# A one-core hybrid decoder layer: VectorE work moved from the solve's levels into the scan, x's tiles turned ahead of the parameters, more matmul fill beside the last head

## The chip, the cores and the metric

The kernel runs on one core of one Trainium2 chip. The core has TensorE for matmuls (PE in the profile, PEld for its weight loads), VectorE (DVE), ScalarE (ACT), GpSimd (POOL), and a queue on SyncE (SP) that issues most DMA transfers. Each engine works through its own instructions in order and waits on semaphores that the others raise. The metric is device microseconds (us) from launch to end, lower is better, as the median of several runs.

## The reference, cut to what matters

One layer on 512 tokens with 1024 channels, all in float32. Its first part, which the change concerns, is:

```
h = rmsnorm(x, attn_norm)
proj = h @ w_in            # columns: qa ka va | qb kb vb zb | bb ab | gates g0 g1
oa = diff_attention(...)   # 8 heads, two softmaxes each, causal, T5 bias
qb, kb, vb = silu(causal_dwconv(qb|kb|vb, conv_b))
decay = exp(where(tril, g[i] - g[j], -inf))
A = eye + where(strict, (k_beta k^T) * decay, 0)
u, w = triangular_solve(A, [v_beta, k_beta * exp(g)])
# scan over chunks: v_new = u - w @ state ; o = q e^g @ state + a @ v_new ; state = ...
ob = rmsnorm(o) * silu(zb)
mixed = sigmoid(g0) * (oa @ w_br_a) + sigmoid(g1) * (ob @ w_br_b)
x = x + mixed @ w_out
```

A gated MLP with a causal convolution of width 3 and a gated per-layer embedding follow, each with its own norm and residual; the change does not touch them.

## The kernel before, in words

Channels lie on the 128 partitions and the 512 tokens along the free side; a weight chunk is 1024 x 128. Float32 products are made of three matmuls: a weight is split into a high and a low half, so are the activations, and `gemm` (L493) issues high x high, low x high and high x low for each of 8 rows of 128 channels. Such a group of three is a **step**; a chunk has 8. SP loads chunks into four slots (`load`, L339), GpSimd makes the high half with a CAST (L447) and the low half with four subtractions (L432), and may start on a chunk when the product of the chunk four before it is done.

**Start.** SP fetches x in four tiles of 128 tokens, the constants and the first weights. ScalarE sums the squares of each tile and forms its factor (L898 to L902), VectorE scales the tile (`scaled`, L1286), TensorE turns it into PSUM (L539), ScalarE writes the normed high half `hn_hi` (L906, with the norm's gain, which lies in the turned parameters `pt`), VectorE the low half `hn_lo` (L1300). TensorE turns the parameters (L529 to L531) and makes `line`, the T5 bias by distance (L534). VectorE copies `pt` and `line`; SP writes `line` to memory and reads it back skewed as `slope` (L355, L358); TensorE flips `slope` into the bias with four matmuls (L554), after the first chunk (`ba`) and before the second (`qa`).

**Head turns.** Then come one lead turn (attention of head 0 only), turns 0 to 6, in which TensorE does the delta rule of head h, the attention of head a = h + 1 and the projections of heads ahead, and a last turn 7 with the delta rule alone. Each turn has an early part, six **levels** (n = 1 to 6) that solve the triangular system by doubling, and a **scan** over four blocks t. In a level TensorE makes a product from `xi` (L673), ScalarE copies it (`ui`), TensorE makes the next from `xt` (L685) and VectorE subtracts it (`xi`, L1485) and turns it (`xt`, L1488). In the scan block t needs `ks` (L718), VectorE's rest (L1534), `v_mm` (L722), VectorE's `vnew` (L1538), `kv` (L727) and the new `state` (L1546). The attention's softmax of row block i goes score (L597), bias and minimum on VectorE (`maxima`, L1356, L1361), exponential on ScalarE (L958), `combine` on VectorE (L1371 to L1373), turn on TensorE (`turn_w`, L604). TensorE's order is written by hand: between these dependent products it does steps of the gemms queued as fill, as many at each place as the tables `STEPS...` say (early, first and second half of each level, scan as (a, b, c) per block, late).

VectorE's other work of head a is spread over the levels: the convolutions of qb, kb, vb (three operations each), `finish_silu` (the product with the sigmoid), `decay` (four operations L1422 that write `dec` from the row of sums `crow`), and `finish_ob`, the last product of the head before. `crow` is fetched by SP (`rows_of`, L367) in the midst of the weight loads, and SP waits there until `decay` of the head before has read the old one.

**After the heads.** The mixing chunks follow (gate, gate, branch, branch per round). In turn 7 the fill is two rounds, eight chunks, of which the branch chunks need the low halves of `o_a` (`low_a`, L1581), one per step. Then ScalarE and VectorE split `o_b` in halves (L1156, L1611).

## Time and profile before

| What | us |
|---|---|
| Median of 3 runs (lowest to highest) | 1233.89 (1231.87 to 1234.51) |
| The profiled execution | 1233.11 |
| Its span, first to last instruction | 1231.3 |
| What lies around the span | 1.8 |
| PE busy in the span | 1193.0 |
| DVE, POOL, ACT busy | 689.6, 622.6, 538.4 |

TensorE is the busiest engine by far, and its busy time is modelled: matmuls overlap, so a busy row does not say that the engine runs at its peak. What can be read is where it sat idle (the brackets in the timeline, with the engine that released it), and how far apart the starts of like matmuls lie. A busy share of another engine says nothing by itself; what counts is whether TensorE waits for it at that place. In the 40 slices of the page the granted clock of TensorE is full but for the first, one around 60 to 90 us, and the last.

### The profile page before, as it was taken

The numbers are of one execution on the slowest core, as the hardware profiler recorded it, in microseconds if no ns is written. First come the engines' busy times: TensorE is split into PE (matmuls) and PEld (weight loads), VectorE is DVE, ScalarE is ACT, GpSimd is POOL, SyncE is SP. The second block draws the span as 40 slices with busy tenths as digits, with TensorE's granted clock in tenths as the row PEclk, the third lists the DMA queues.
The fourth block names the chain that finished last, engine by engine and source line by source line (L and its number), as shares of the span: only waits on it lengthen the run. The fifth ranks groups of instructions, "written<-read, shape, count | busy, mean of one in ns | idle before, by whom it ended". The sixth has DMA issues, their size and how long they took to land.

```text
span 1231.3 us, 19049 instructions
## 1 busy us (share of the span) xinstructions
PE 1193.0 (97%) x6526; PEld 933.2 (76%) x6526; DVE 689.6 (56%) x1157; ACT 538.4 (44%) x923; POOL 622.6 (51%) x766
## 2 busy tenths in 40 slices
PE   5989999999999999999999999999999999999998
PEld 3766776767676777766787888888888888888886
DVE  4276668685858586778340233446677723651534
ACT  4254554555454545456232212454444422432542
POOL 5643454445343453444563654466656664574552
PEclk9989999999999999999999999999999999999999
DMA  8231212221212113211222362333332342332223
GB/s 254 74 99 53 61 52 61 69 60 53 61 52 76 54 35 78 69 52 52 65 75 84 86 187 68 93 97 88 117 103 86 101 120 71 100 102 86 66 85 89
DMA packets 192404, 102.66 MB, mean 83 GB/s; under 512 B 3798, under 2 KB 191177, under 8 KB 192329
## 3 DMA queue, kind: packets, MB, share of 16 engines
q1 hardware_dynamic: 191948, 101.55, 28.9%
q8 instruction: 42, 0.69, 0.2%
q14 instruction: 33, 0.27, 0.1%
q10 hardware_dynamic: 381, 0.15, 0.0%
HBM read 99.57 MB, written 2.13 MB: 83 GB/s over the span
## 4 chain that ended last, share of the span: by engine, by line
PE 82%; DVE 9%; ACT 5%; issue 1%; DMA 1%; SPq 0%; DVEq 0%; ACTq 0%
PE bank L493 68%; PE bank L597 2%; PE bank L673 2%; PE bank L685 2%; PE bank L611 1%; ACT junk_k L1039 1%; PE bank L604 1%; DVE qb L1402 1%; ACT silu L976 1%; PE bank L643 1%; DVE ct L1415 1%; ACT silu L977 1%; DMA tab<-in_rel_bias 1%; DVE first_x L1439 1%; DVE oa_lo L1581 1%
## 5 line engine op out<-in xcount | busy, mean ns | idle before, releaser
L432 POOL TENSOR_TENSOR w_lo<-w_raw,w_hi 128x256 fp32r<-128x256 f32 x692 | 548.5, 826 | 259.4 <-ACT w_hi L875 253.7
L493 PE MATMUL bank<-hn_hi,w_hi 128*128 128x512 f32 x1000 | 423.6, 424 | 1.0 <-DVE o_a L1588 1.0
L493 PE MATMUL bank<-hn_hi,w_lo 128*128 128x512 f32 x1000 | 391.9, 392 | 0.0
L493 PE MATMUL bank<-hn_lo,w_hi 128*128 128x512 f32 x1000 | 391.2, 391 | 0.0
L447 POOL CAST w_hi<-w_raw 128x1024 fp32r<-128x1024 f32 x70 | 74.1, 1059 | 332.7 <-PE bank L493 319.9
L493 PEld LDWEIGHTS bank<-hn_hi,w_hi 128*128 128x128 f32 x1000 | 188.4, 188 | 49.7 <-issue 12.5
L493 PEld LDWEIGHTS bank<-hn_hi,w_lo 128*128 128x128 f32 x1000 | 188.0, 188 | 40.9
L493 PEld LDWEIGHTS bank<-hn_lo,w_hi 128*128 128x128 f32 x1000 | 188.9, 189 | 36.7 <-issue 6.5
L875 ACT ACTIVATE w_hi<-w_raw 128x1024 fp32r<-128x1024 f32 x111 | 117.9, 1062 | 76.7 <-PE bank L493 68.7
L1690 DVE SCALAR_TENSOR_TENSOR u<-vr,pt,u 128x511 f32<-128x511 f32 x88 | 89.3, 1015 | 8.0 <-DVE vr L1684 0.3
L1684 DVE TENSOR_TENSOR vr<-bank,rs 128x512 f32<-128x512 f32 x44 | 30.4, 691 | 72.3 <-PE bank L493 67.2
L493 PE MATMUL bank<-fa_hi,w_hi 128*128 128x512 f32 x176 | 68.5, 389 | 0.0
L493 PE MATMUL bank<-fa_lo,w_hi 128*128 128x512 f32 x176 | 68.5, 389 | 0.0
L493 PE MATMUL bank<-fa_hi,w_lo 128*128 128x512 f32 x176 | 68.5, 389 | 0.0
L1207 ACT ACTIVATE u<-vr,pt 128x512 f32<-128x512 f32 x44 | 35.9, 817 | 38.4 <-DVEq L1685 37.6
L1071 ACT ACTIVATE ui<-bank 128x256 f32<-128x256 f32 (+1 forms) x48 | 18.4, 384 | 62.2 <-PE bank L673 55.9
L1724 DVE TENSOR_TENSOR x<-x,bank 128x512 f32 x16 | 11.0, 687 | 61.2 <-PE bank L493 60.5
L964 ACT ACTIVATE wT<-bank 128x128 f32<-128x128 f32 (+3 forms) x32 | 14.0, 438 | 67.4 <-PE bank L604 67.4
L958 ACT ACTIVATE pr<-bank,ast 128x128 f32<-128x128 f32 (+3 forms) x64 | 33.8, 528 | 20.4 <-DVE ast L1361 18.4
L1212 ACT ACTIVATE fa_hi<-tn 128x512 fp32r<-128x512 f32 x22 | 13.9, 633 | 65.6 <-DVE tn L1702 65.6
L673 PEld LDWEIGHTS bank<-xi,ct 64*64 64x64 f32 x640 | 22.0, 134 | 24.7 <-issue 14.2
L1627 DVE TENSOR_TENSOR sg<-sg,bank 128x512 f32<-128x512 f32 x8 | 5.5, 687 | 62.8 <-PE bank L493 62.8
(277 smaller groups left out, 1769.8 us busy)
## 6 DMA issues: line engine op xcount, KB each, us to landing
w_raw<-in_w_in SPq DMA_DIRECT2D x73, 512.0 KB, 3.8
w_raw<-in_w_up SPq DMA_DIRECT2D x44, 512.0 KB, 3.8
w_raw<-in_w_down SPq DMA_DIRECT2D x16, 512.0 KB, 4.1
w_raw<-in_w_br_a SPq DMA_DIRECT2D x8, 512.0 KB, 4.1
w_raw<-in_w_br_b SPq DMA_DIRECT2D x8, 512.0 KB, 4.1
w_raw<-in_w_out SPq DMA_DIRECT2D x8, 512.0 KB, 4.2
w_raw<-in_w_ple_gate SPq DMA_DIRECT2D x8, 512.0 KB, 4.2
w_raw<-in_w_down SPq DMA_DIRECT2D x8, 384.0 KB, 3.4
```

Of the source, the lines that this page charges most:

```text
L432: ins = pool.tensor_tensor(wlo[c.slot][:, ks, :], raw[c.slot][:, ks, :], whi[c.slot][:, ks, :].bitcast(F32), ALU.subtract)
L447: pool.tensor_copy(whi[c.slot][:, :, :], raw[c.slot][:, :, :]).then_inc(high_ready, 1)
L493: mm = pe.matmul(acc, w[c.slot][:, i, :], xx[:, x0 + i, :], start=(i == 0 and n == 0), stop=last)
L597: mm = pe.matmul(bank[3 + j][:, 0:(i + 1) * P], qa[s, i * P:(i + 1) * P], ka[s, 0:(i + 1) * P], start=True, stop=True)
L673: mm = pe.matmul(packed(7, 0, t, q), ct[n % 2][q, t, :], xi[q, t, :], start=True, stop=True)
L685: mm = pe.matmul(packed(5, 0, t, q), xt[q, t, :], ui[q, t, :], start=True, stop=True)
L875: done(nc.scalar.activation(whi[c.slot][:, :, :], raw[c.slot][:, :, :], ACT.Copy), high_ready, c.number + 1)
L958: done(nc.scalar.activation(pr[j][:, 0:w], bank[3 + j][:, 0:w], ACT.Exp, bias=ast[:, 2 + j:3 + j], scale=-1.0, accum_out=ast[:, 4 + j:5 + j]),
L1071: done(nc.scalar.activation(ui[q, :, :], packed(7, part=q), ACT.Copy), "ui", h * (NL - 1) + n)
L1207: done(nc.scalar.activation(u[:, :], v[:, :], ACT.Identity, bias=col(PA_FBIAS + q * KF, f), scale=col(PA_TAP[2] + q * KF, f)), "u_made", 2 ...
L1684: done(V.tensor_tensor(v[:, :], bank[c.bank][:, :], rs[:, :], ALU.mult), bank_free[c.bank], c.uses + 1)
L1690: link(V.scalar_tensor_tensor(out=u[:, back:], in0=v[:, 0:T - back], scalar=col(PA_TAP[j] + q * KF, f), in1=u[:, back:], op0=ALU.mult, op1 ...
```

## The change

The start turns x's tiles as they come, and the parameters before the last tile, into bank 0; `line` is made after x, and VectorE copies it between the second and the third `hn_lo`. In the turns, `finish_silu` of qb, `finish_ob` and `decay` leave the levels and join the scan's side list, which VectorE works off one by one after each `vnew` and each `state`; ScalarE's square of qb, the norm of k and the exponential of `dec` move to the scan accordingly, and the count `b_silu` now counts kb first. In turn 6 a step moves from level 6 to the scan. The last turn's fill grows by two chunks and its steps are dealt out anew; what is left of the fill runs on around the last sum of `o_b`. The halves of `o_b` are made later, the low ones in two lots between mixing products.

```diff
-STEPS_LAST = ((5, 2, 2, 2, 2), (3,) * 6, (3, 3, 3, 3, 3, 2), (2, (1, 1), (1, 1, 2), (1, 1, 1), (1, 1, 1)), (0, 0))
+STEPS_LAST = ((7, 2, 2, 3, 3), (3,) * 6, (4, 3, 3, 3, 3, 3), (3, (1, 1), (1, 1, 2), (1, 2, 2), (1, 2, 2)), (0, 0))
...
+            for t in range(NT):
+                if t == NT - 1:
+                    pe.wait_ge(sem("params_in"), 16 * 13)
...
+            pe.wait_ge(sem("lines_in"), 16 * 2)
+            pe.wait_ge(sem("tab_set"), 1)
+            pe.matmul(bank[6][0:H, 0:LINE], tab[:, :], hot[:, :], start=True, stop=True).then_inc(sem("line_mm"), 1)
...
+            fill += [gemm(stream.mix_a.at(q, 2), hn_hi, hn_lo) for q in range(2)]
+            f = turn(H - 1, None, fill, attention=False, more_a=False, steps=STEPS_LAST)
             f.step(1)
             ob_sum(H - 1)
             f.rest()
-            run(gemm(stream.mix_a.at(1, 2), hn_hi, hn_lo))
...
-                            square_q(a)
                         if n == 4:
-                            act.wait_ge(sem("rows_read"), a + 1)
-                            done(nc.scalar.activation(dec[:, :, :], dec[:, :, :], ACT.Exp), "dec", a + 1)
                             keep_w(a, 2)
...
-                    silu_exp(a, 2)
+                    square_q(a)
+                    k_norm(a)
                     act.wait_ge(sem("a_out"), a + 1)
                     done(nc.scalar.activation(pr[1][:, :], bank[3][:, :], ACT.Square), "oa_sq", a + 1)
-                    k_norm(a)
+                    silu_exp(a, 2)
                     if delta and more_a:
                         gate_z(h, at("zb"), attention)
+                    act.wait_ge(sem("rows_read"), a + 1)
+                    done(nc.scalar.activation(dec[:, :, :], dec[:, :, :], ACT.Exp), "dec", a + 1)
...
             for c in range(KD):
+                if c == 2:
+                    dve.wait_ge(sem("line_mm"), 1)
+                    done(V.tensor_copy(line[:, :], bank[6][0:H, 0:LINE]), "line_ready", 1)
...
                             maxima(a, 2)
-                            steps(finish_silu(a, 0))
                     if n == 3 and attention:
-                        decay(a)
                         combine(a, 2)
...
-                    side = conv(a, 2, at("vb"))
+                    side = finish_silu(a, 0) + conv(a, 2, at("vb"))
+                    if h > 0:
+                        side = side + [lambda: finish_ob(h - 1)]
+                    side = side + [lambda: decay(a)]
```

TensorE's order at the start, before (L529 to L531 are the parameters, L534 `line`, L539 x's tiles of 6 channel rows, L545 the other two rows):

```order
L529 MATMUL bank<-sq,prow 128x124
L530 MATMUL bank<-sq,prow 128x88
L531 MATMUL bank<-sq,prow 128x88
L534 MATMUL bank<-hot,tab 8x384
L539 MATMUL bank<-sq,x_tok 128x128 x24
L545 MATMUL bank<-sq,x_tok 128x128 x8
```

and in the changed kernel:

```order
L537 MATMUL bank<-sq,x_tok 128x128 x18
L531 MATMUL bank<-sq,prow 128x124
L532 MATMUL bank<-sq,prow 128x88
L533 MATMUL bank<-sq,prow 128x88
L537 MATMUL bank<-sq,x_tok 128x128 x6
L542 MATMUL bank<-hot,tab 8x384
L546 MATMUL bank<-sq,x_tok 128x128 x8
```

Three of the four tiles now stand ahead of the parameters, and `line` behind all four.

VectorE's order in levels 2 and 3 of a turn, before (`vbt` is the turned v, `bank<-bank,bias` and `ast` the third softmax block, `qb<-qb,silu` is `finish_silu`, `dec` is `decay`):

```order
L1502 TENSOR_TENSOR vbt<-bank,kroot 128x512
L1356 TENSOR_TENSOR bank<-bank,bias 128x256 x2
L1361 TENSOR_REDUCE ast<-bank 128x1 x2
L1402 TENSOR_TENSOR qb<-qb,silu 128x512
L1415 TENSOR_TENSOR ct<-lt,sq 128x256
L1485 TENSOR_TENSOR xi<-xi,bank 128x256
L1488 STREAM_TRANSPOSE xt<-xi 128x256
L1422 SCALAR_TENSOR_TENSOR dec<-crow,gates,sq 128x128 x4
L1371 RECIPROCAL ast<-ast 128x2
```

and in the changed kernel:

```order
L1505 TENSOR_TENSOR vbt<-bank,kroot 128x512
L1359 TENSOR_TENSOR bank<-bank,bias 128x256 x2
L1364 TENSOR_REDUCE ast<-bank 128x1 x2
L1418 TENSOR_TENSOR ct<-lt,sq 128x256
L1488 TENSOR_TENSOR xi<-xi,bank 128x256
L1491 STREAM_TRANSPOSE xt<-xi 128x256
L1374 RECIPROCAL ast<-ast 128x2
```

The product ahead of `xi` and the four operations behind `xt` are gone from here. They stand in the scan, whose blocks t = 2 and 3 read like this before, from the rest of block 2 on:

```order
L1534 SCALAR_TENSOR_TENSOR vbt<-bank,gates,vbt 128x128
L1538 TENSOR_SCALAR vbt<-bank 128x128
L1546 SCALAR_TENSOR_TENSOR state<-state,egl,bank 128x128
L1534 SCALAR_TENSOR_TENSOR vbt<-bank,gates,vbt 128x128
L1538 TENSOR_SCALAR vbt<-bank 128x128
```

and in the changed kernel (turns 1 to 6):

```order
L1538 SCALAR_TENSOR_TENSOR vbt<-bank,gates,vbt 128x128
L1542 TENSOR_SCALAR vbt<-bank 128x128
L1447 TENSOR_TENSOR o_b<-o_b,sqo 128x512
L1550 SCALAR_TENSOR_TENSOR state<-state,egl,bank 128x128
L1425 SCALAR_TENSOR_TENSOR dec<-crow,gates,sq 128x128 x4
L1538 SCALAR_TENSOR_TENSOR vbt<-bank,gates,vbt 128x128
L1542 TENSOR_SCALAR vbt<-bank 128x128
```

`finish_ob` now stands ahead of block 2's state and `decay` between it and the rest of block 3.

## Rows read from the trace of the kernel before

**Rows 1.** Waits of TensorE: who for whom, us in total, times, longest.

```profile
PE bank L673 <- DVE xi L1485: 7.5, 8, 1.5
```

**Rows 2.** Timeline of the start: start us, us, engine, line, operation, tiles, count.

```profile
13.09 0.20 ACT L902 ACTIVATE sm<-sm 128x1 f32<-128x1 f32 x1
15.36 0.55 DVE L1295 COPY line<-bank 8x384 f32<-8x384 f32 x1 [1.35 <-PE bank L534]
18.86 1.41 ACT L906 ACTIVATE hn_hi<-bank,pt 128x512 fp32r<-128x512 f32 x2 [5.58 <-PE bank L539]
18.95 0.36 SPq L358 DMA_DIRECT2D slope<-bias_line  x1
19.66 6.25 DVE L1300 SCALAR_TENSOR_TENSOR hn_lo<-bank,pt,hn_hi 128x512 fp32r<-128x512 f32 x8 [1.49 <-ACT hn_hi L906]
27.22 1.88 PE L554 MATMUL bank<-slope,sq 128*128 128x512 f32 x4
31.48 0.80 PE L493 MATMUL bank<-hn_hi,w_hi 128*128 128x512 f32 x1
```

**Rows 3.** DMA issues: KB each, median us from issue to landing.

```profile
slope<-bias_line SPq DMA_DIRECT2D x1, 1024.0 KB, 5.5
```

**Rows 4.** Timeline of the lead turn; brackets are idle time and releaser.

```profile
64.47 1.05 DVE L1372 TENSOR_SCALAR pr<-pr,ast,sm 128x256 f32<-128x256 f32 x1
71.77 0.58 ACT L958 ACTIVATE pr<-bank,ast 128x384 f32<-128x384 f32 x1
71.86 3.29 DVE L1422 SCALAR_TENSOR_TENSOR dec<-crow,gates,sq 128x128 f32<-128x128 f32 x4
76.66 0.90 PE L604 MATMUL bank<-sq,pr 128*128 128x128 f32 x3 [3.16 <-DVE pr L1373]
100.92 1.13 PE L567 MATMUL bank<-sqr,sq 128*128 128x512 f32 x2 [2.09 <-ACT sqr L915]
```

**Rows 5.** Lead turn by stretches: length, busy us (instructions) by engine, clock, DMA.

```profile
75.70:82.60 6.90, 5.94 (x14) 3.36 (x15) 4.78 (x9) 2.64 (x5) 0.03 (x1) 0.51 0.67 173
82.60:89.50 6.90, 6.90 (x38) 5.76 (x37) 5.64 (x8) 3.93 (x8) 4.37 (x5) 0.99 0.06 17
```

**Rows 6.** Timeline of turn 3, levels 3 and 4, then scan.

```profile
325.91 1.11 DVE L1402 TENSOR_TENSOR qb<-qb,silu 128x512 f32<-128x512 f32 x1
328.50 0.68 PE L673 MATMUL bank<-xi,ct 64*64 64x64 f32 x16 [0.86 <-DVE xi L1485]
328.87 1.14 DVE L1422 SCALAR_TENSOR_TENSOR dec<-crow,gates,sq 128x128 f32<-128x128 f32 x4
355.10 0.35 DVE L1546 SCALAR_TENSOR_TENSOR state<-state,egl,bank 128x128 f32<-128x128 f32 x1 [0.65 <-PE bank L727]
356.05 1.04 POOL L447 CAST w_hi<-w_raw 128x1024 fp32r<-128x1024 f32 x1 [7.51 <-PE bank L493]
357.10 0.35 DVE L1534 SCALAR_TENSOR_TENSOR vbt<-bank,gates,vbt 128x128 f32<-128x128 f32 x1 [1.65 <-PE bank L718]
357.75 0.38 PE L722 MATMUL bank<-vbt,xf 128*128 128x128 f32 x2
```

**Rows 7.** Timeline of POOL: first chunk whose load stands behind the row fetch.

```profile
370.57 1.04 POOL L447 CAST w_hi<-w_raw 128x1024 fp32r<-128x1024 f32 x1 [1.46 <-PE bank L493]
```

**Rows 8.** Timeline of turn 6's scan, turn 7's beginning and end.

```profile
552.86 0.49 PE L718 MATMUL bank<-state,kb 128*128 128x128 f32 x2 [0.56 <-DVE state L1546]
564.94 1.16 PE L652 MATMUL bank<-qb,kb 128*128 128x128 f32 x8 [1.08 <-DVE o_b L1566]
571.95 6.73 DVE L1581 TENSOR_TENSOR oa_lo<-o_a,oa_hi 128x512 fp32r<-128x512 f32 x6
580.14 0.68 PE L673 MATMUL bank<-xi,ct 64*64 64x64 f32 x16 [1.50 <-DVE xi L1485]
580.51 1.57 DVE L1581 TENSOR_TENSOR oa_lo<-o_a,oa_hi 128x512 fp32r<-128x512 f32 x2
622.99 0.69 DVE L1568 SCALAR_TENSOR_TENSOR sqo<-sqb,sqo 128x512 f32<-128x512 f32 x1
```

More of the change, by code:

```diff
@@ L742, in turn @@
                         qk_sum(h + 2, n, at(name))
-                f.rest()
+                if attention:
+                    f.rest()
+                return f
             def fill_of(seg, names, h=0):
@@ L760, in _ @@
                          for q in range(2)]
-            turn(H - 1, None, fill, attention=False, more_a=False, steps=STEPS_LAST)
-            f = Fill(gemm(stream.mix_a.at(0, 2), hn_hi, hn_lo))
+            fill += [gemm(stream.mix_a.at(q, 2), hn_hi, hn_lo) for q in range(2)]
+            f = turn(H - 1, None, fill, attention=False, more_a=False, steps=STEPS_LAST)
             f.step(1)
@@ L1119, in turn @@
                         gate_z(h, at("zb"), attention)
-                if more_a:
+                if more_a and delta:
                     prep_r(h + 2, 0, at("qa"))
                     prep_qk(h + 2, 1, at("ka"))
+                if more_a and not delta:
+                    prep_qk(h + 2, 1, at("ka"))
+                    prep_r(h + 2, 0, at("qa"))
                 if delta:
@@ L1150, in _ @@
             ob_r(H - 1)
-            act.wait_ge(sem("ob_done"), H + 1)
-            act.wait_ge(sem("ga_used"), 4)
-            for k in range(H):
-                done(nc.scalar.activation(ob_hi[:, k, :], o_b[:, k, :], ACT.Copy), "o_high", H + k + 1)
             def mix(seg, n, made, used, ahead, own=2):
@@ L1170, in mix @@
                     high(seg.at(q + 3, n))
+            act.wait_ge(sem("ga_used"), 4)
             mix(stream.mix_a, 2, "ga_made", "ga_used", 0, own=0)
+            act.wait_ge(sem("ob_done"), H + 1)
+            for k in range(H):
+                done(nc.scalar.activation(ob_hi[:, k, :], o_b[:, k, :], ACT.Copy), "o_high", H + k + 1)
             with act.Fori(3, KD // 2) as n:
@@ L1402, in end @@
                     done(V.tensor_tensor(y[:, :], y[:, :], silu[n % 2][:, :], ALU.mult), *(
[L1403 removed]
+                        ("b_silu", h * 2 + (2 - n)) if n < 2 else ("vb_ready", h + 1)))
                 return [end]
@@ L1515, in turn @@
                         combine(a, 3)
-                    if n == 6 and h > 0:
+                    if n == 6 and h > 0 and not attention:
                         finish_ob(h - 1)
@@ L1607, in _, with low_b @@
             mix_a(3, stream.mix_a.at(3, 1), sqr[1])
-            for k in range(H):
-                dve.wait_ge(sem("o_high"), H + k + 1)
-                done(V.tensor_tensor(ob_lo[:, k, :], o_b[:, k, :], ob_hi[:, k, :].bitcast(F32), ALU.subtract),
-                     "o_split", H + k + 1)
-            def mix_a_turn(n):
-                for q in range(2):
-                    mix_a(n * 2 + (4 + q), stream.mix_a.at(2 + q, n + 2), sg[q])
-            LINKS[mix_a_turn] = 0
-            loop(KD // 2 - 2, mix_a_turn)
+            def low_b(chunks):
+                for k in chunks:
+                    dve.wait_ge(sem("o_high"), H + k + 1)
+                    done(V.tensor_tensor(ob_lo[:, k, :], o_b[:, k, :], ob_hi[:, k, :].bitcast(F32), ALU.subtract),
+                         "o_split", H + k + 1)
+            for k in range(4, KD):
+                mix_a(k, stream.mix_a.at(2 + k % 2, k // 2), sg[k % 2])
+                if k in (5, 6):
+                    low_b(range(4 * k - 20, 4 * k - 16))
             def mix_b_turn(n):
```

36 lines of the change are left out of this document (13 added, 23 removed).

## The prediction, made before the changed kernel was run

> **What bounds the kernel now.** I read the waits of TensorE first, then its timeline for brackets, since only its idle time and its slow stretches can be won: nothing in the change removes a matmul. The view of waits [rows 1] names one wait that comes back: the product from `xi` (L673) waits for VectorE eight times, 7.5 us in all. Seven are alike, one a turn, 0.86 us at level 3 [rows 6]; the eighth, 1.50 us, is in turn 7 [rows 8]. The other losses are single: the start, where the first product on `qa` begins at 31.48 [rows 2]; the lead turn, with idle times of 3.16 and 2.09 us [rows 4] and, after the first, a clock of about 0.5 [rows 5]; and four places in turns 6 and 7 [rows 8]. A bracket counts from the modelled end of the last matmul; the next could have started slightly sooner, so that 0.86 is worth some 0.93 in starts.
>
> **Turns 0 to 6, level 3: what goes.** `xi` is late because VectorE first does `finish_silu` of qb, 1.11 us from 325.91, and the next `ct`; TensorE then starts at 328.50 [rows 6]. The change takes the 1.11 us out, so `xi` is ready about 1.1 us sooner, 0.2 ahead of TensorE's own pace. I find no later place in the levels that is short: `decay` (1.14 us) leaves too. Gain 0.93 x 7 = 6.5 us.
>
> **What comes back in the scan.** Block 2's state runs from 355.10 to 355.45, block 3's rest starts at 357.10 and TensorE takes its result at 357.75 [rows 6]: it is done at 357.45, 0.3 us ahead. In turns 1 to 5 `finish_ob` now stands ahead of that state, in the 0.65 us for which VectorE waited there [rows 6]; at about 0.7 us (as large as `sqo`'s 0.69 [rows 8]) it moves the state's end to 355.55. Then `decay`. Alone its four operations take 1.14 us [rows 6], to 356.7: free. But GpSimd begins a CAST of 1.04 us at 356.05 [rows 6], and beside GpSimd the same four took 3.29 us in the lead turn [rows 4], 0.82 each. Two would be done before the CAST, the third at about 357.1, the fourth at 357.9; the rest of block 3 is then done at 358.35 instead of 357.45, and TensorE starts 0.65 us late. Bounds: nothing (no slowing) and 1.5 (all four at 0.82). I take 0.65, as the CAST starts in the middle. Turn 0 has no `finish_ob`, its `decay` lies ahead of block 2's state and ends before the CAST; in turn 6 the fill has no chunk that ends there, so no CAST starts. Sum of the turns: 0.93 + 5 x 0.28 + 0.93 = **3.3 us gained** (from -1.0 to 6.5).
>
> The Trainium skill (SBUF — State Buffer, section Who interferes with whom) speaks against this place: a VectorE instruction with two SBUF inputs and a GpSimd instruction that reads SBUF exclude each other, and the second waits until the first has ended. The trace agrees in kind, 3.29 against 1.14 us for the same four operations [rows 4, 6]. By that rule alone the fourth would also wait for a whole subtraction behind the CAST; as an estimate from that page the loss would be some 0.85 us a turn, 1.0 us in all on top of the sum.
>
> **Lead turn.** Its third turn of weights (L604) starts at 76.66 after 3.16 us of idle time, because `combine` of block 2 stands behind `decay`, which begins at 71.86 and takes 3.29 us [rows 4]. With `decay` gone `combine` waits for ScalarE's second exponential, ended at 72.35 [rows 4]. It has three operations, 1.3 us alone and up to 2.4 beside GpSimd (a scale of only 256 columns took 1.05 there [rows 4]); with the slow ones it is done at 74.9 and TensorE idles 1.4 us instead of 3.16: 1.7 us gained. The clock: it fell within that gap, and in the 6.9 us from 75.70 TensorE got 14 matmuls done where the next 6.9 us hold 38 [rows 5]; 5.9 us of work at half speed cost 3.0. A gap of 2.09 us did not lower the clock [rows 4], so 1.4 should not: 3.0 gained. Behind that the chain is VectorE's and ScalarE's again, and TensorE gets 0.5 us of new waits before the fourth turn of weights, since it arrives sooner than `combine`. At 100.92 it waits 2.09 us for the square of `ka_raw` [rows 4]; ScalarE now makes that before the factor of `qa`, 1.35 us sooner in its order, but behind the moved square, norm and `dec`: about 1.1 us of waiting remain, and 0.5 more goes before the next turn's scores. Sum 1.7 + 3.0 - 0.5 + 1.0 - 0.5 = **4.7 us gained**, from 3.5 (clock regained late) to 6.3 (`combine` at its own speed).
>
> **Start.** The last tile's factor is ready at 13.29 [rows 2]. Scaled beside GpSimd (about 1.1 us), turned (1.3 at the half clock) and with `pt` copied (0.9, beside the turning), the first `hn_hi` starts near 15.6 instead of 18.86 and the first `hn_lo` near 16.4 instead of 19.66; the chain of eight runs at 0.78 us each [rows 2]. The `ba` product, over at 27.22 before, is over near 24.0. But `line` moves from 15.36 to behind two `hn_lo`, about 18.0, and everything on SP's queue behind it with it: the store, `slope` (issued at 18.95 before, near 21.5 now; 5.5 us to land [rows 3], so near 27.0) and the lead turn's loads, which have time. Before, `slope` lay 2.7 us ahead of its use at 27.22; now TensorE waits for it some 2.8 us. The bias takes 4.26 us before (27.22 to 31.48 [rows 2]), about 3.7 after, as VectorE is free to copy it. `qa` then starts near 30.8: 0.7 us gained, if the clock holds. A gap of 2.8 us lies between 2.09, which left the clock, and 3.16, which lowered it [rows 4, 5], and nearer the second: I take it that it falls, at half the lead turn's price, 1.5 us. **0.8 us lost** (from 2.3 lost at the full price to 0.7 gained).
>
> **Turn 6.** The step moved to the scan stands where TensorE waits 0.56 us for the state at 552.86 [rows 8]; level 6 doesn't need it. **0.6 gained** (0 to 0.7).
>
> **Turn 7.** Two more steps cover the 1.08 us at 564.94; and the 1.50 at 580.14 [rows 8] should go. But the fill then runs into the first branch chunk's later steps, which need `oa_lo`: six done at 578.68, the last two at 582.08, since they stand behind level 1 on VectorE [rows 8]. By its new order TensorE needs the eighth before the turn of vb and level 2, so it waits there instead. Before, five steps at 0.69 (three matmuls some 0.23 apart) and two products at 0.73 took it from 580.14 to 585.0, the eighth step done; after, that step ends near 582.8, with the vb turn and the two products, 1.9 us, still to do. 0.4 gained, up to 1.1 where GpSimd's slowing shifts off `oa_lo`; I take 0.6. At the end only three steps instead of four stand between the last product and the sum of `o_b`, which needs `sqo`, done at 623.68 [rows 8]: 0.4 lost. The two chunks themselves are work that is done anyway; the later halves of `o_b` have over 10 us of slack. **0.2 gained** (-0.4 to 1.1).
>
> **Sum.** 3.3 + 4.7 - 0.8 + 0.6 + 0.2 = 8.0 us. The profiled execution took 1233.11, 0.8 less than the median of 1233.89; 8.0 off both gives 1225.1 and **1225.9** for the median.
>
> **The rivals.** *The scan takes `decay` without loss and the start keeps its clock:* 3.2 + 1.5 and perhaps 1 in the lead turn more, 1219 to 1222. For it: everything is off the path when GpSimd is idle. Against: the CAST's start lies inside. *The stall only changes places:* `decay` slowed from the first operation, 1.5 us in five turns, and the clock's full price: 4.3 + 1.5 less, 1230 to 1232, no change that counts. By the skill's rule as estimated above, with all else as summed, 1226.9. *Slower: SP's queue.* `crow` may only be fetched behind `decay`, today at 330.0, now near 358, and four weight loads queue behind it. GpSimd needs the first of these at 370.57 [rows 7]; fetch and two loads take 8 to 10 us, so it comes 3 us or more ahead, and TensorE needs that chunk as the fourth of the next turn, some 15 us later still. Only if the loads came over 20 us late would TensorE wait; it would take 1.6 us in each of seven turns to eat the 8 and end at 1237. Nothing in the trace shows such landings.
>
> **How the numbers follow.** My forecast, 1222 to 1229.5, 0.62; clean scan and clock, 0.18; change of places, 0.14; slower by SP's queue or something like it, 0.06. The range 1219.5 to 1230.5 leaves out the end of the first rival, most of the second and the third. A measurement tells about 0.2%, 2.5 us, from no change: faster (below 1231.4) 0.90, same 0.06, slower 0.04.
>
> **What would show it.** Right: no bracket at L673 in turns 0 to 6; brackets of 0.3 to 0.8 at block 3's `v_mm` in turns 1 to 5 with `decay` at 2 us or more; full clock at 60 to 90 us; a bracket of 2 to 3 us before the bias at the start, released by `slope`. Wrong: a bracket at GpSimd's CAST released by a DMA in the turns, `decay` at 1.14 us there, or the lead turn's clock still low.

## The result, and where the time went

The changed kernel takes 1222.46 us as a median (1222.02 to 1223.24) where the kernel before takes 1233.89, a ratio of 0.9913 with a 95% interval from 0.9900 to 0.9926. That is 11.4 us faster; 8.0 were predicted, and 1222.46 lies inside the predicted range of 1219.5 to 1230.5, and 0.5 us inside the lower end of the forecast proper, 1222 to 1229.5. The two profiled executions, 1233.11 and 1222.66 us, have spans of 1231.3 and 1220.9 us, so 10.4 us have to be found between the two traces. Starts read in the two timelines divide them:

| Stretch | before | after | gained | predicted |
|---|---|---|---|---|
| Start, to the first product on `qa` | 31.48 | 28.71 | 2.77 | -0.8 |
| Lead turn, from its first score to turn 0's | 50.05 | 45.35 | 4.70 | 4.7 |
| Turns 0 to 6, from there to turn 6's last `v_mm` | 453.80 | 450.45 | 3.35 | 3.9 |
| Turn 7 and mixing, from there to the first product on `mixed` | 198.18 | 198.59 | -0.41 | 0.2 |
| All that follows | 474.93 | 474.95 | 0.0 | 0.0 |

Between the first two rows lie 22.9 us in both traces, from `qa` to the first score. So the total is larger than predicted because of the start; the turns and the end brought 1.2 us less than their terms. The lead turn fits to a tenth of a microsecond, and still its explanation did not survive the experiments as it was written.

### The profile page after: what moved, and what is told of

Read it like the earlier page. It is cut to its first block, busy times and chain, and to the rows that moved or that the text cites. A ratio compares the mean times of both kernels' runs of the same rounds, so it can differ in the third digit from the quotient of the medians.

```text
span 1220.9 us, 19031 instructions
## 1 busy us (share of the span) xinstructions
PE 1195.5 (98%) x6526; PEld 931.7 (76%) x6526; DVE 682.4 (56%) x1157; ACT 538.4 (44%) x923; POOL 617.8 (51%) x766
## 4 chain that ended last, share of the span: by engine, by line
PE 90%; DVE 6%; ACT 3%; issue 1%; DMA 1%; ACTq 0%; DVEq 0%
PE bank L493 74%; PE bank L686 2%; PE bank L674 2%; PE bank L598 2%; PE bank L612 1%; PE bank L568 1%; DVE dec L1425 1%; PE bank L605 1%; DVE oa_lo L1585 1%; PE bank L644 1%; PE bank L723 1%; PE bank L627 1%; PE bank L653 1%; PE bank L731 1%; DMA slope<-bias_line 0%
## 5 line engine op out<-in xcount | busy, mean ns | idle before, releaser
L1488 DVE TENSOR_TENSOR xi<-xi,bank 128x256 f32<-128x256 f32 x40 | 16.9, 421 | 41.9 <-PE bank L686 40.7
```

## The profile after

The view of TensorE's waits of the changed kernel (who for whom, us in total, times, longest), cut to the rows that bear on the change:

```profile
PE bank L723 <- DVE vbt L1538: 2.4, 4, 0.6
PE bank L605 <- DVE pr L1376: 1.8, 3, 1.2
PE bank L493 <- DVE oa_lo L1585: 1.7, 2, 1.6
PE bank L568 <- ACT sqr L917: 1.1, 2, 0.8
PE bank L598 <- DVE ka L1349: 1.1, 3, 0.4
PE bank L627 <- DVE sqo L1572: 0.4, 1, 0.4
PE bank L555 <- DMA slope<-bias_line: 0.4, 1, 0.4
```

The eight waits at the product from `xi` [rows 1] are gone. Four waits at block 3's `v_mm` (L723) stand there instead, and `oa_lo` and `sqo` (both turn 7) are new. `slope` costs 0.35 us in this execution, not the 2.8 of the prediction.

The start, from the timelines of SP and TensorE, first the store of `line` before, then the changed kernel:

```profile
15.93 0.30 SPq L355 DMA_DIRECT2D bias_line<-line  x1
```

```profile
18.21 0.30 SPq L355 DMA_DIRECT2D bias_line<-line  x1
19.61 0.36 SPq L358 DMA_DIRECT2D slope<-bias_line  x1
25.31 3.96 PE L555 MATMUL bank<-slope,sq 128*128 128x512 f32 x8 [0.35 <-DMA slope<-bias_line]
28.71 0.79 PE L493 MATMUL bank<-hn_hi,w_hi 128*128 128x512 f32 x1
```

The copy of `line` starts at 17.64, near the predicted 18.0, and its store leaves at 18.21. But `slope` follows 1.4 us later, not 3.0 as before, where the store left at 15.93 and `slope` at 18.95 [rows 2].

The lead turn after (VectorE, then TensorE), which answers to [rows 4], and behind it the fourth turn of weights of the kernel before:

```profile
70.00 0.93 DVE L1375 TENSOR_SCALAR pr<-pr,ast,sm 128x384 f32<-128x384 f32 x1
71.98 0.55 PE L605 MATMUL bank<-sq,pr 128*128 128x128 f32 x3 [1.22 <-DVE pr L1376]
80.71 0.66 PE L605 MATMUL bank<-sq,pr 128*128 128x128 f32 x4 [0.27 <-DVE pr L1376]
93.30 1.12 PE L568 MATMUL bank<-sqr,sq 128*128 128x512 f32 x2 [0.84 <-ACT sqr L917]
```

```profile
87.69 0.60 PE L604 MATMUL bank<-sq,pr 128*128 128x128 f32 x4
```

The wait before the third turn of weights is 1.22 us (predicted 1.4, before 3.16), the one before the sum of `ka_raw`'s squares 0.84 (predicted 1.1, before 2.09). The granted clock is 1.00 throughout: from 71.98 to 80.71 are 8.73 us, where the same stretch took 11.03 before (76.66 to 87.69).

Block 2 and 3 of turn 3's scan after (VectorE, GpSimd, TensorE), which answers to [rows 6], and `decay` in turn 5, where no CAST starts beside it:

```profile
344.98 0.69 DVE L1447 TENSOR_TENSOR o_b<-o_b,sqo 128x512 f32<-128x512 f32 x1
345.70 0.35 DVE L1550 SCALAR_TENSOR_TENSOR state<-state,egl,bank 128x128 f32<-128x128 f32 x1
346.09 2.48 DVE L1425 SCALAR_TENSOR_TENSOR dec<-crow,gates,sq 128x128 f32<-128x128 f32 x4
346.55 1.05 POOL L447 CAST w_hi<-w_raw 128x1024 fp32r<-128x1024 f32 x1 [7.56 <-PE bank L493]
348.60 0.35 DVE L1538 SCALAR_TENSOR_TENSOR vbt<-bank,gates,vbt 128x128 f32<-128x128 f32 x1
349.01 0.49 PE L723 MATMUL bank<-vbt,xf 128*128 128x128 f32 x2 [0.59 <-DVE vbt L1538]
479.40 1.14 DVE L1425 SCALAR_TENSOR_TENSOR dec<-crow,gates,sq 128x128 f32<-128x128 f32 x4
```

`decay` takes 2.48 us where the CAST starts inside it and 1.14 where none does. Turns 1 to 4 show the 2.48 and the bracket, turns 0, 5 and 6 neither.

Turn 7 after (VectorE, then TensorE), which answers to [rows 8]: the two old waits, 1.08 and 1.50 us, are gone, and two new ones stand there.

```profile
560.82 7.12 DVE L1585 TENSOR_TENSOR oa_lo<-o_a,oa_hi 128x512 fp32r<-128x512 f32 x6
570.54 0.50 PE L493 MATMUL bank<-oa_hi,w_hi 128*128 128x512 f32 x1 [1.58 <-DVE oa_lo L1585]
619.59 1.13 PE L627 MATMUL bank<-sqo,sq 128*128 128x512 f32 x2 [0.38 <-DVE sqo L1572]
```

## The experiments

Each kernel ran beside the kernel before, whose median lay between 1232.6 and 1233.4 us in these series; the changed kernel's 1222.46 us is the value to compare with, taken beside a 1233.89. Medians of two series can thus differ by some 1 us for no reason of the kernels. Where a median is too coarse, the stretch in the trace is given.

### The start

**Old start put back** into the changed kernel: TensorE's and VectorE's pieces of the start as in the kernel before (VectorE's part is shown).

```diff
-            for t in range(NT):
-                scaled(t)
+            scaled(0)
+            scaled(1)
             dve.wait_ge(sem("params_T"), 1)
...
+            dve.wait_ge(sem("line_mm"), 1)
+            done(V.tensor_copy(line[:, :], bank[6][0:H, 0:LINE]), "line_ready", 1)
+            scaled(2)
+            scaled(3)
```

> The changed kernel with the start of the kernel before put back: parameters and bias line turned first, x's tiles behind them, the line copied ahead of the last two scaled tiles. Reading of the changed kernel's trace: its start is worth 2.8 us, since the first product on qa begins at 28.71 us there and at 31.48 before. Then this kernel takes 1222.5 + 2.8 = 1225.3 us, qa begins at 31.4 to 31.6, and every turn behind it is as in the changed kernel. Rival, the prediction's own term: the start loses 0.8 us, so that putting the old one back gives 1221.7. Second rival, the head start is eaten later by the weight loads: 1222.5.

Measured: 1225.14 us, ratio to before 0.9937 [0.9921, 0.9954], 2.7 us slower than the changed kernel, with the first product on `qa` at 31.18. The start's gain is real and nothing eats it later; the term of -0.8 is refuted.

Why it is a gain shows at the store of `line`. The start put back, SP's timeline; then the kernel before and the changed kernel by stretches of a microsecond while the store is under way (the last two columns are the DMA engines' busy share and GB/s):

```profile
15.56 0.30 SPq L355 DMA_DIRECT2D bias_line<-line  x1
18.73 0.36 SPq L358 DMA_DIRECT2D slope<-bias_line  x1
```

```profile
16.00:17.00 1.00, 1.00 (x7) 1.00 (x6) 1.00 (x1) 0.00 (x0) 1.00 (x2) 1.00 1.17 314
```

```profile
18.00:19.00 1.00, 1.00 (x7) 1.00 (x6) 0.93 (x2) 0.93 (x3) 1.00 (x2) 1.00 0.06 14
```

With the old start the store takes 3.2 us (3.0 in the kernel before); it is issued while weight loads move 314 GB/s and is over when they are: in the kernel before the DMA share falls to 0.12 by 18.6, and `slope` is issued at 18.95. The changed kernel issues the store when the loads are done, and it takes 1.4. Issued 2.3 us later, the store was over only 0.7 us later.

**The line three, and two, low halves later:**

```diff
-                if c == 2:
+                if c == 5:
                     dve.wait_ge(sem("line_mm"), 1)
```

> The changed kernel with the copy of the bias line three low halves later (between the fifth and the sixth). Its store then starts near 20.6 us instead of 18.21, with the DMA engines idle. Theory A: store to slope's issue takes 1.4 us as in the changed kernel, since the 3.0 us of the kernel before came from weight loads that were still landing; slope lands near 27.6, TensorE waits about 2.6 us before the bias instead of 0.35, and a wait of that length leaves its clock at full: 2.3 us lost, 1224.8 us. Rival B, the step of the prediction: the clock falls behind such a wait, 1.5 to 3.0 us more, 1226.3 to 1227.8. Rival C: the store takes 3 us by itself whenever it is issued; slope lands near 29.2, the wait is 4.2 us, 1226.4 us or more.

Measured: 1227.28 us (1224.97 to 1227.86), ratio 0.9948 [0.9932, 0.9965]. SP and TensorE, and the stretch behind (the clock is the third number from the end):

```profile
20.90 0.30 SPq L355 DMA_DIRECT2D bias_line<-line  x1
22.30 0.36 SPq L358 DMA_DIRECT2D slope<-bias_line  x1
27.96 6.32 PE L555 MATMUL bank<-slope,sq 128*128 128x512 f32 x8 [3.71 <-DMA slope<-bias_line]
```

```profile
28.00:33.70 5.70, 5.70 (x8) 2.26 (x9) 1.55 (x3) 0.00 (x0) 4.72 (x7) 0.54 1.19 299
```

The store again takes 1.4 us, so rival C falls. The wait is 3.71 us, not theory A's 2.6, since the `ba` product is over at 24.25, 0.7 us sooner than in the changed kernel's profiled execution, and `slope` comes 0.4 later than I had worked out. Behind it the clock is at the lower of its two levels, 1.2 GHz, nearly to the first product on `qa`: from the first bias matmul to there are 5.76 us instead of 3.40. The step "the clock falls" (rival B) was right in kind; its price is 2.4 us here.

With `c == 4` instead:

> The changed kernel with the copy of the bias line two low halves later (between the fourth and the fifth), a step between the changed kernel (0.35 to 1.3 us of waiting before the bias) and the run with three (3.7 us, clock at half behind it in the profile; three of four executions near 1227.5, one at 1225.0). The store is issued near 19.8 us, slope lands near 26.9, TensorE waits 2.3 to 2.6 us, close to the 2.8 that the prediction expected of the changed kernel. Theory: the clock falls in some executions only, so their times fall into two groups, near 1224.0 (only the wait) and near 1225.5 to 1226.5. Rival A, the step of the prediction as it stands: every execution falls, 1225.5 us or more. Rival B: the clock always holds, as it did behind the 2.09 us of the lead turn before: all near 1224.0 us.

Measured: 1224.45 us, ratio 0.9932 [0.9915, 0.9949]; the executions took 1224.09, 1224.42, 1224.48 and 1226.95, with mean granted clocks of 0.998, 0.999, 0.997 and 0.995. In the profiled one (1224.09) the wait is 1.63 us, shorter than expected, because `ba` was over only at 25.31, and the clock is full behind it. One execution of four is 2.5 us longer, at the lowest mean clock of the four. That its clock fell at this place is likely but was not seen, since that execution has no timeline.

**How much the start varies by itself.** Nine profiled kernels, the changed one among them, have this start. In them `ba` is over between 23.95 and 26.10, and `qa` begins between 28.61 and 29.36. Where `ba` is over near 24.0, TensorE waits 1.2 to 1.3 us for `slope` and loses nothing by it, as in the kernel of the swap below, where `qa` begins at 28.71 as well:

```profile
25.31 3.96 PE L555 MATMUL bank<-slope,sq 128*128 128x512 f32 x8 [1.34 <-DMA slope<-bias_line]
```

With `ba` over at 24.0, the wait of the kernel with `c == 4` would be some 2.9 us (an estimate: 26.94 less 24.0).

### The lead turn

**`decay` back in level 3 of the lead turn, alone:**

```diff
                     if n == 3 and attention:
+                        if not delta:
+                            decay(a)
                         combine(a, 2)
...
-                    side = side + [lambda: decay(a)]
+                    if delta:
+                        side = side + [lambda: decay(a)]
```

> The changed kernel with the four operations of the decay back in level 3, in the lead turn alone. Theory: they stand ahead of combine of block 2 again, take about 3.3 us beside GpSimd, TensorE idles about 3.2 us before its third turn of weights, and its clock falls for some 7 us behind that: the lead turn gives back its 4.7 us, or 4.2 to 4.7 since the other moves stay, 1226.7 to 1227.2 us. Rival: the low clock of the kernel before had another cause than that idle time, for example the heavy DMA traffic at that place; then only the idle time comes back, 1.8 us, 1224.3 us, with the clock at full. Second rival: neither, since other work on VectorE covers it: 1222.5.

Measured: 1222.79 us (1222.65 to 1223.06), ratio 0.9919 [0.9902, 0.9935]. The theory, which is the prediction's, fell: nothing comes back. VectorE and TensorE:

```profile
67.97 1.94 DVE L1425 SCALAR_TENSOR_TENSOR dec<-crow,gates,sq 128x128 f32<-128x128 f32 x4
71.86 0.55 PE L605 MATMUL bank<-sq,pr 128*128 128x128 f32 x3 [1.22 <-DVE pr L1376]
```

`decay` begins right behind the maxima and is over at 69.91, 0.3 us behind the exponential that `combine` waits for anyway; `combine`'s scale then takes 0.66 us instead of 0.93, and TensorE's wait is the same 1.22. What had held it until 71.86 [rows 4] was the operation ahead of it, the product with qb's sigmoid.

**That product back too, and that product alone** (the first is shown; the counts of `b_silu` in the lead turn, which go back with it, are cut):

```diff
                             maxima(a, 2)
+                            if not delta:
+                                steps(finish_silu(a, 0))
                     if n == 3 and attention:
+                        if not delta:
+                            decay(a)
                         combine(a, 2)
...
-                    side = finish_silu(a, 0) + conv(a, 2, at("vb"))
+                    side = conv(a, 2, at("vb"))
+                    if delta:
+                        side = finish_silu(a, 0) + side
...
-                    side = side + [lambda: decay(a)]
+                    if delta:
+                        side = side + [lambda: decay(a)]
```

> The changed kernel with both the product with qb's sigmoid (finish_silu, level 2) and decay (level 3) back in their old places, in the lead turn alone. With decay alone put back the time stayed (1222.8 us): decay began right behind the maxima, at 67.97, and was over at 69.91, when combine could begin anyway. Theory: it is the pair that costs, since the product waits for ScalarE's sigmoid (about 68.3) and decay then begins beside GpSimd's CAST; combine is over near 73.9, TensorE idles some 3.1 us before its third turn of weights and its clock falls for some 7 us: 4.2 to 4.9 us lost, 1226.7 to 1227.4 us. Rival: the gain of the lead turn comes from ScalarE's new order (square, norm and exponential of the decay moved behind), which stays as changed here: 1222.5 us. Second rival: the wait comes back but the clock holds: 1224.3 us.

> The changed kernel with the product with qb's sigmoid alone back in level 2 of the lead turn, decay left in the scan. Theory of the pair: the product waits for the sigmoid until about 68.3, takes 0.7 to 1.1 us and is over before ScalarE's second exponential (69.6), which combine needs anyway: nothing lost, 1222.5 us (up to 0.3 more). Rival: the product, standing behind a wait for ScalarE, is the whole cause: 1226.7 to 1227.4 us.

Measured: with both 1225.78 us (ratio 0.9945 [0.9928, 0.9962]), with the product alone 1223.25 us (0.9925 [0.9909, 0.9942]). The 0.8 us of the second above the changed kernel are mostly not the lead turn's: `qa` begins 0.45 us later in its profiled execution, and from there to turn 0's product of qb and kb it takes 71.75 us against 71.68. With both, VectorE and TensorE, then the five microseconds behind (clock third from the end):

```profile
68.45 0.69 DVE L1405 TENSOR_TENSOR qb<-qb,silu 128x512 f32<-128x512 f32 x1 [0.33 <-ACT silu L979]
69.18 3.29 DVE L1425 SCALAR_TENSOR_TENSOR dec<-crow,gates,sq 128x128 f32<-128x128 f32 x4
73.97 0.55 PE L605 MATMUL bank<-sq,pr 128*128 128x128 f32 x3 [3.15 <-DVE pr L1376]
```

```profile
75.00:80.00 5.00, 5.00 (x16) 2.59 (x15) 3.58 (x7) 2.33 (x5) 0.00 (x0) 0.69 0.84 220
```

The wait of the kernel before is back to a hundredth (3.15 against 3.16 us), `decay` takes its 3.29 us, and the clock falls. It is the pair that costs: the product's wait for ScalarE pushes `decay` beside GpSimd, and either one alone fits ahead of `combine`. The loss is 3.1 us (from `qa` to that product of turn 0: 28.74 to 103.49 against 28.71 to 100.39), 1.9 of it the longer wait; what the clock took is 1.4 us (9.87 against 8.73 us to the fourth turn of weights, which in the changed kernel holds 0.27 of waiting). That is less than the 4.2 to 4.9 us expected, since the same sum gives 2.6 us for the clock of the kernel before.

**ScalarE's old order at the end of the lead turn:**

```diff
-                if more_a and delta:
+                if more_a:
                     prep_r(h + 2, 0, at("qa"))
                     prep_qk(h + 2, 1, at("ka"))
-                if more_a and not delta:
-                    prep_qk(h + 2, 1, at("ka"))
-                    prep_r(h + 2, 0, at("qa"))
```

> The changed kernel with ScalarE's order at the end of the lead turn as before: the factor of qa ahead of the copy and square of ka_raw. Theory: the lead turn's 4.7 us are 3.1 to 3.3 from VectorE's pair (put back: 1225.8 us) and the rest from this order, as ScalarE then makes the square of ka_raw 1.3 us later and is the bound there: 1.0 to 1.3 us lost, 1223.5 to 1223.8 us, with a wait of about 2 us before the sum of ka_raw's squares instead of 0.84. Rival: ScalarE's total work ahead of the scores is the bound whatever its order; the wait moves and 1222.5 us stays.

Measured: 1225.51 us (1225.02 to 1225.91), ratio 0.9934 [0.9917, 0.9951], 3.1 us slower, where the theory had 1.0 to 1.3. TensorE and the stretch behind:

```profile
94.66 2.07 PE L568 MATMUL bank<-sqr,sq 128*128 128x512 f32 x2 [2.23 <-ACT sqr L917]
```

```profile
95.00:100.00 5.00, 5.00 (x17) 3.02 (x17) 0.84 (x2) 1.85 (x3) 0.49 (x1) 0.72 0.42 108
```

The wait is 2.23 us, as expected, but the clock falls behind it; the two matmuls take 2.07 us instead of 1.12, and from there to turn 0's scores it is 4.64 us instead of 3.61, of which 0.41 was a wait. So the two parts do not add up to 4.7: put back one at a time they cost 3.1 and 2.4 us in the profiled stretch, since each brings a fall of the clock of its own, where the kernel before had only one: behind its 2.09 us the two matmuls took 1.13 [rows 4].

### The scan

**`decay` ahead of `finish_ob`:**

```diff
-                    side = finish_silu(a, 0) + conv(a, 2, at("vb"))
+                    side = finish_silu(a, 0) + conv(a, 2, at("vb")) + [lambda: decay(a)]
                     if h > 0:
                         side = side + [lambda: finish_ob(h - 1)]
-                    side = side + [lambda: decay(a)]
```

> The changed kernel with decay and finish_ob exchanged in the scan's list: decay ahead of block 2's state, finish_ob behind it. Theory: decay's four operations are long (2.48 us against 1.14) only because GpSimd's CAST begins beside them; ahead of the state they end before the CAST, take 1.14 us, and the single operation of finish_ob (0.69 us) beside the CAST is short enough, so that the four waits of 0.6 us at block 3's product go. That is 4 x 0.6 to 4 x 0.88 us: 1219.0 to 1220.1 us. Rival: whatever stands last in the list is late because the list itself is too long for the scan; the waits stay at 0.6 us: 1222.5 us. Second rival: finish_ob waits for the whole CAST (1.04 us) and then takes 0.69, which leaves a wait of about 0.3 in each: 1221.0 to 1221.5 us.

Measured: 1218.67 us (1218.62 to 1219.53), ratio 0.9887 [0.9870, 0.9903]: 3.8 us faster than the changed kernel by moving one line. VectorE, GpSimd and TensorE in turn 3:

```profile
343.25 1.14 DVE L1425 SCALAR_TENSOR_TENSOR dec<-crow,gates,sq 128x128 f32<-128x128 f32 x4
344.81 0.69 DVE L1447 TENSOR_TENSOR o_b<-o_b,sqo 128x512 f32<-128x512 f32 x1
344.82 1.58 POOL L447 CAST w_hi<-w_raw 128x1024 fp32r<-128x1024 f32 x1 [7.57 <-PE bank L493]
346.54 0.38 PE L723 MATMUL bank<-vbt,xf 128*128 128x128 f32 x2
```

No bracket at `v_mm` is left. The turns 1 to 5 take 65.78 us each, against 66.65 (turns 1 to 4) and 66.22 (turn 5): 3.9 us. Both rivals fall: the list is not too long, and `finish_ob` is not held up, since it began a hundredth ahead of the CAST, which waited instead (1.58 against 1.05 us). Turn 5's 0.44, which the theory did not have, comes with the wait of 0.36 us for `ka` before its next scores, which is gone as well.

### The last turn

**Fill, steps and halves of `o_b` as before:**

```diff
-STEPS_LAST = ((7, 2, 2, 3, 3), (3,) * 6, (4, 3, 3, 3, 3, 3), (3, (1, 1), (1, 1, 2), (1, 2, 2), (1, 2, 2)), (0, 0))
+STEPS_LAST = ((5, 2, 2, 2, 2), (3,) * 6, (3, 3, 3, 3, 3, 2), (2, (1, 1), (1, 1, 2), (1, 1, 1), (1, 1, 1)), (0, 0))
...
-            fill += [gemm(stream.mix_a.at(q, 2), hn_hi, hn_lo) for q in range(2)]
```

> The changed kernel with the last turn's fill, its steps and the halves of o_b as before. Reading of the two traces: from the last product of turn 6's scan to the first product on mixed, the changed kernel takes 0.4 us longer than the kernel before. Theory: that is the fill, which ends in two places sooner but waits for oa_lo (1.58 and some smaller gaps) and for sqo (0.38): without it 1222.1 us, with the waits of 1.1 us before the product of qb and kb and of 1.5 us at level 2's xi back. Rival, the prediction's term: the fill is worth 0.2 us: 1222.7 us. Second rival: the late halves of o_b cost too, and leaving them out gives 1 us or more: 1221.5 us or less.

Measured: 1222.70 us (1222.53 to 1223.05), ratio 0.9921 [0.9904, 0.9938]; the median can't tell 0.4 us. The stretch can: from turn 6's last `v_mm` to the first product on `mixed` it takes 198.20 us, against 198.59 in the changed kernel and 198.18 before, with the old waits back:

```profile
554.38 0.38 PE L653 MATMUL bank<-qb,kb 128*128 128x128 f32 x1 [1.09 <-DVE o_b L1571]
569.57 0.33 PE L674 MATMUL bank<-xi,ct 64*64 64x64 f32 x4 [1.49 <-DVE xi L1489]
```

So the larger fill loses 0.4 us. It covers these two waits, 2.58 us in all, and pays with 1.58 us and two shorter delays for `oa_lo` (steps that start 1.02 and 1.14 us apart instead of 0.69; one of them shows a bracket, 0.16) and 0.38 for `sqo`, 2.7 us in all; the rest of the loss shows no bracket.

### Towards a faster kernel

**Three edits together:** the swap; the line's copy ahead of the first low half (`c == 0`); and in turn 7 `qeg` and `kdec`, taken out into a function `q_and_k`, behind the low halves of `o_a`:

```diff
+                    if attention:
+                        q_and_k(h)
...
                             low_a(range(6, 8))
+                            q_and_k(h)
```

> The changed kernel with three edits: decay ahead of finish_ob in the scan (1218.7 us alone), the copy of the bias line ahead of the first low half instead of behind the second, and in the last turn the two products that the scan needs (qeg, kdec) behind the low halves of o_a instead of ahead of them. Theory: the line's store is issued near 16.0 us but finds the weight loads still landing, as before, so that slope is issued near 18.6 instead of 19.6 and lands near 24.2; TensorE's 0.35 to 1.3 us wait before the bias goes. In the last turn the low halves are 2.1 us sooner, so the wait of 1.58 us and the smaller ones ahead of it go. Together 1.9 to 3.0 us: 1215.7 to 1216.8 us. Rival for the start: the earlier store is worth nothing, as the bias copies on VectorE are the bound behind it: 0.3 to 1 us less gain. Rival for the last turn: the wait goes to level 2's xi or to the scan, which needs qeg and kdec: 1.6 to 2.1 us less, 1217.8 us.

Measured: 1218.12 us (1216.77 to 1219.45), ratio 0.9881 [0.9865, 0.9898], less than expected. The last turn did what the theory says: 196.54 instead of 198.59 us. The start lost it, and by neither story; VectorE stood still in front of TensorE's product for the line, which comes after all of x:

```profile
18.02 0.55 DVE L1301 COPY line<-bank 8x384 f32<-8x384 f32 x1 [2.19 <-PE bank L542]
```

The copy came at 18.02, hardly later than in the changed kernel (17.64), but now with eight low halves behind it; `qa` began at 30.93.

**Two edits, the line left where the change has it:**

> The changed kernel with two edits: decay ahead of finish_ob in the scan, and in the last turn qeg and kdec behind the low halves of o_a. The copy of the bias line stays where the changed kernel has it, since ahead of the first low half it made VectorE wait 2.19 us for TensorE's product and qa began at 30.93 us instead of 28.71. Theory: the edits add, 3.8 us in the turns and 2.05 us in the last turn (196.5 instead of 198.6 us from turn 6's last product from vbt to the first product on mixed): 1222.5 - 3.8 - 2.05 = 1216.6 us. Rival: the last turn's gain was bound to the late start of the kernel before it; 1218.7 us.

Measured: 1217.14 us (1217.01 to 1217.27), ratio to the kernel before 0.9866 [0.9849, 0.9882], the fastest of this study: 16.3 us less than the 1233.44 beside it, 5.3 less than the changed kernel. VectorE and TensorE in turn 7:

```profile
555.32 7.05 DVE L1589 TENSOR_TENSOR oa_lo<-o_a,oa_hi 128x512 fp32r<-128x512 f32 x6
565.15 0.50 PE L493 MATMUL bank<-oa_hi,w_hi 128*128 128x512 f32 x1 [0.38 <-DVE oa_lo L1589]
```

The edits add. In the profiled execution the start was 0.65 us later than in the changed kernel's (`qa` at 29.36), which would account for the 0.5 us above the expected 1216.6; the other executions have no timeline.

**One step of turn 6's fill moved to the scan's end**, on top of these two:

```diff
-STEPS_LATE = ((3, 2, 1, 1, 2), (2,) * 6, (1, 1, 1, 1, 1, 1), (3, (1, 0), (1, 1, 1), (1, 1, 1), (1, 1, 1)), (0, 0))
+STEPS_LATE = ((3, 1, 1, 1, 2), (2,) * 6, (1, 1, 1, 1, 1, 1), (3, (1, 0), (1, 1, 1), (1, 1, 1), (1, 1, 1)), (0, 0))
```

> The kernel best2 with one step of turn 6's fill moved from ahead of the first turn of weights to the end of the scan, where TensorE waits 0.46 us for VectorE's last vnew. Theory: the step covers that wait, and the turn of weights finds its tile ready: 0.3 to 0.45 us faster than best2. Rival: TensorE now reaches the turn of weights before VectorE has its tile, and the same time is lost there: no difference.

Measured: 1217.64 us (1217.38 to 1217.91), ratio 0.9871 [0.9854, 0.9887], 0.5 us slower than without it. The wait of 0.46 us at the scan's end is gone, and turn 6 (from its product of qb and kb to turn 7's) takes 56.61 us instead of 55.99: the rival was right in kind, and its price was higher than the gain. TensorE reached two places too early:

```profile
497.91 0.33 PE L605 MATMUL bank<-sq,pr 128*128 128x128 f32 x1 [0.28 <-DVE pr L1376]
503.60 0.27 PE L686 MATMUL bank<-ui,xt 64*64 64x64 f32 x2 [0.24 <-ACT ui L1073]
```

## Why the prediction was right, and where it was not

**Start: wrong, by 3.6 us.** The step that failed is the issue of `slope`, "near 21.5 now"; it was 19.61. I took the 3.0 us from store to `slope` as the store's own price. It was the price of the loads in flight; without them it is 1.4 in twelve kernels. So TensorE had `slope` at 25.31 instead of 27.0 (1.7 us of the miss), waited 0.35 and not 2.8, and the clock had nothing to fall behind (1.5); the bias took 3.40 for 3.7. Some 0.9 us of the shorter wait is only `ba` being over late in this execution. The steps on the x tiles were nearly right: first `hn_lo` at 16.06 (16.4), `ba` over at 24.96 (24.0, as in three other kernels with this start). That the total still lies in the range is the range's width; this term had the wrong sign. The step on the clock was right in kind: 3.71 us made it fall, and even 2.23 did elsewhere.

**Lead turn: right in size, half right in cause.** The waits came out as worked out (1.22 for 1.4, 0.84 for 1.1), and so did the regained clock: 11.03 against 8.73 us, 2.3 net of the new wait, for which the sum had 3.0 - 0.5. But the step "because `combine` of block 2 stands behind `decay`" named the wrong edit. The long `decay` was a consequence of the product ahead of it, which waited for ScalarE. Moving either would have done; the sum came out since the change moved both, which is luck as far as this step goes. That the wait for `ka_raw` shrinks through ScalarE's order was right; how much hangs on it was not seen, because a wait of that length can take the clock with it.

**Turns 0 to 6: right, a little too high** (turns counted from one product of qb and kb to the next). Turn 0 gained 0.95 (0.93). In turns 1 to 4 the levels gave their 0.93 each, and the scan took 0.88 back (block 2's to block 3's `v_mm`: 4.96 us against 4.08), where the sum had 0.65. That leaves 0.05; 0.07 to 0.14 were measured, and 0.25 in turn 4, whose block 3 had been slower before (4.45). Behind its row, the Trainium skill (SBUF — State Buffer, section Who interferes with whom) did better than my value: a VectorE operation with two SBUF inputs that comes second waits for GpSimd's whole instruction. The estimate from it was 0.85, and the runs agree: in turn 3 the third of the four operations, begun 0.07 us behind the CAST, ended 0.14 us after it, and the fourth, begun at 347.67, ended 0.15 us after GpSimd's first subtraction. They took 1126 and 897 ns, the shortest 347 (the tile view of `dec`: least, median and longest in ns).

```profile
L1425 DVE SCALAR_TENSOR_TENSOR dec<-crow,gates,sq x4: 347/624/1126, 346.1 to 347.7; 128x128 f32<-128x128 f32 x4
```

Turn 5 gained 0.48, more than the 0.28 of its term, because in it, too, no CAST starts beside `decay`; I had said so of turn 6 only. (Why turn 5's comes late is told with the rivals.) Turn 6 to its last `v_mm` gained 1.33 (1.53). The cost was avoidable: the prediction saw that 1.14 us fitted ahead of the CAST and did not ask which of the two list entries should stand there.

**Turn 7: wrong sign, 0.6 off.** Both old waits went, and the new ones for `oa_lo` and `sqo` came where they were said to come. The step that failed is the raise from the 0.4 us worked out to 0.6, "where GpSimd's slowing shifts off `oa_lo`": it did not, six took 7.12 us, 1.19 each, where 6.73 stood before. The eighth step ended where it was said to, 24.7 us behind turn 6's last `v_mm` (24.6). Counted at the same number of products done (a matmul at 0.23), level 2 was only some 0.1 us ahead of the kernel before, and the wait for `sqo` then took some 0.6 where the sum had 0.4. What the sum did not see is that `oa_lo` stood behind two products that nothing needed yet: moving these was worth 2.05 us.

**The rivals.** *Slower: SP's queue* acted once, and the other way round; the bracket at GpSimd's CAST released by a DMA, named as a sign of being wrong, did appear, and so did `decay` at 1.14 us in turn 5. Ahead of turn 6 the row fetch stands before the second load of the turn, not the fourth. SP could issue it only behind turn 5's `decay`, at 480.56 instead of 463.64, and the load behind it released GpSimd's CAST at 488.53; 9.5 us ahead of the earlier trace, as the changed kernel then is, it would have begun near 480 by that shift (489.65 before):

```profile
480.56 0.37 SPq L367 DMA_DIRECT2D crow<-cum_rows_out  x1
488.53 1.16 POOL L447 CAST w_hi<-w_raw 128x1024 fp32r<-128x1024 f32 x1 [16.24 <-DMA w_raw<-in_w_in]
```

No bracket on TensorE names a weight, so the late chunk cost nothing. By that estimate it would have met `decay` (479.40 to 480.54) had it come in time; being late it did not, and turn 5 lacks the 0.6 us wait.

*Change of places* happened in turns 1 to 4, where 0.88 of the 0.93 us went back, though not the 1.5 of that rival. *Clean scan and clock* is what the start did and what the swap made of the scan; with both, 1218.7, the time is below even that rival's.

## What to carry to other kernels

When an operation on a waiting engine looks long or late, look one instruction further up: the one to move may be the one that waited, and putting the pieces back, each alone and then together, is what told the pair from a culprit here. Before pricing a transfer that moves, see what the DMA engines were doing while it ran; a latency read while others are in flight is not the transfer's own. Where VectorE work is put beside GpSimd's conversions, the order within the same list, chosen so that the many small two-input operations end before the conversion starts, was worth 3.8 us, more than all the turns had gained.

## What the runs showed of the hardware

**A wait can cost twice.** Behind idle times of TensorE of 3.71, 3.15 and 2.23 us the granted clock fell to its lower level, which took 2.4, 1.4 and about 1.4 us more (in the kernel before, behind 3.16 us, 2.6). Behind 2.09 us [rows 4] and 1.63 us it did not in the profiled executions. Among four executions of each, one of the kernel with 3.71 us stayed 2.3 us shorter than the rest, and one of that with 1.63 was 2.5 us longer. These two have no timeline, and as the end of `ba` differs by up to 2 us between executions, their waits may have had other lengths; so the rows show no limit between harmless and harmful waits. The kernel before, with two such waits, spread over 1231.9 to 1234.5 us, the changed one over 1.2 us.

**Who comes first.** The CAST that found `finish_ob` begun 0.01 us earlier took 1.58 us, and `finish_ob` its usual 0.69; the `decay` whose third operation found the CAST begun took 2.48 us, and the CAST its usual 1.05. In these rows the order of starting makes the difference.

**A store behind loads.** From issue of the 12 KB store of `line` to the issue of the read that waits for it: 3.0 and 3.2 us with loads in flight, 1.4 in each of twelve kernels without. The Trainium skill (DMA: Bandwidth & Descriptors, section Queues, rings and completion order) says that each DMA engine takes a queue's descriptors in ring order. That agrees: SP issues the loads and the store, and the store was over just behind the loads ahead of it. Whether their order or their bandwidth held it, no run here separates.
